# Reordering VectorE's work around four hand-overs to TensorE in a two-layer decoder trunk

### What does this kernel compute?

```python
for l in range(DEPTH):                                   # DEPTH = 2
    mod = (silu(c) @ ada_w[l] + ada_b[l])                # six modulation parts of 1024
    sh1, sc1, gt1, sh2, sc2, gt2 = split(mod, 6)
    h = rms_norm(x, norm1_g[l]) * (1 + sc1) + sh1
    x = x + gt1 * token_mixer(h, ...)
    h = rms_norm(x, norm2_g[l]) * (1 + sc2) + sh2
    x = x + gt2 * conv_gated_mlp(h, ...)                 # w_up, 3-tap conv, silu(a) * b, w_down
return rms_norm(x, final_g)

def token_mixer(h, ...):
    proj = h @ w_in
    y_a = latent_attention(proj) @ w_out_mla             # 8 heads
    y_b = differential_attention(proj) @ w_out_diff      # 4 heads, two softmaxes each
    y_c = conv_module(proj) @ w_out_conv                 # 31-tap conv, layer norm, silu
    g = sigmoid(gate_in)                                 # three gates
    return (g[0] * y_a + g[1] * y_b + g[2] * y_c) @ w_o
```

### What does the change do?

It moves instructions in the programs of VectorE and TensorE, and removes or adds none:

- at step 14 VectorE computes `W` (the softmax weights of the fourth differential head) ahead of the low half of chunk 16, instead of behind it;
- at step 35 VectorE merges the output projection's two banks first, and then forms the low part of the last latent output (`oAL`), instead of the other way round;
- at step 38 VectorE forms the low parts `hL` of the last two pairs of the merged branches ahead of the low half of chunk 40, instead of behind it (step 37 keeps its order);
- ScalarE still copies the rows of the last modulation part at step 59, but TensorE collects them after chunk 60 instead of chunk 59, and VectorE adds the bias a step later.

```diff
-ADA_REDUCE_AT = {12: 0, 29: 1, 39: 2, UP + 4 * UP_LOOPS: 3}
+ADA_EVICT_AT = {12: 0, 29: 1, 39: 2, UP + 4 * UP_LOOPS: 3}
+ADA_REDUCE_AT = {12: 0, 29: 1, 39: 2, UP + 4 * UP_LOOPS + 1: 3}
...
             def ada_evict_at(l, n):
 
-                q = ADA_REDUCE_AT.get(n)
+                q = ADA_EVICT_AT.get(n)
...
+            def latent_low(l, p):
+
+                dve.wait_ge(o_hi, l * 4 + p + 1)
+                dve.tensor_tensor(oAL[:, p, :], OB[:, 0:T], oAH[:, p, :].bitcast(F32), ALU.subtract).then_inc(ob_read, 1)
+
+            def merged_low(l, n):
+
+                for i in range(2 * (n - WO + 2), 2 * (n - WO + 2) + 2):
+                    dve.wait_ge(m_hi, l * 4 + i + 1)
+                    dve.scalar_tensor_tensor(flat(hL[:, 2 * i:2 * i + 2, :]), flat(buf[:, 2 * i:2 * i + 2, :]), 0.5,
+                                             flat(hH[:, 2 * i:2 * i + 2, :]).bitcast(F32), ALU.mult,
+                                             ALU.subtract).then_inc(m_lo, 1)
+
             def mixer_step(l, n):
+                if n == MLA + 1:
+                    weights(l, SCORES_AT[n - 1])
                 if n < OUTS:
                     low(l, n + 2)
...
-                if n - 1 in SCORES_AT:
+                if n - 1 in SCORES_AT and n != MLA + 1:
                     weights(l, SCORES_AT[n - 1])
...
-                if n in VALUES_AT and VALUES_AT[n][1] == "M":
-                    use = VALUES_AT[n]
-                    p = int(use[2])
-                    dve.wait_ge(o_hi, l * 4 + p + 1)
-                    dve.tensor_tensor(oAL[:, p, :], OB[:, 0:T], oAH[:, p, :].bitcast(F32),
-                                      ALU.subtract).then_inc(ob_read, 1)
+                if n in VALUES_AT and VALUES_AT[n][1] == "M" and n < OUTS:
+                    latent_low(l, int(VALUES_AT[n][2]))
...
+                    if n in VALUES_AT:
+                        latent_low(l, int(VALUES_AT[n][2]))
+                    if n == WO - 1:
+                        merged_low(l, n)
                     low(l, n + 2)
-                if n >= WO - 2:
-                    for i in range(2 * (n - WO + 2), 2 * (n - WO + 2) + 2):
-                        dve.wait_ge(m_hi, l * 4 + i + 1)
-                        dve.scalar_tensor_tensor(flat(hL[:, 2 * i:2 * i + 2, :]), flat(buf[:, 2 * i:2 * i + 2, :]), 0.5,
-                                                 flat(hH[:, 2 * i:2 * i + 2, :]).bitcast(F32), ALU.mult,
-                                                 ALU.subtract).then_inc(m_lo, 1)
+                    if n == WO - 2:
+                        merged_low(l, n)
```

### Where does the old version spend its time?

The page is one execution under the profiler, slowest core; times in us unless marked ns, Lnnn a source line. Parts: engine busy times, 40 slices in busy tenths (PEclk is TensorE's granted clock), DMA queues, the critical chain, the costliest instruction groups (busy, mean ns, idle before and its releaser), DMA issues.

```text
span 993.5 us, 18813 instructions
## 1 busy us (share of the span) xinstructions
PE 965.8 (97%) x7795; PEld 909.8 (92%) x7795; DVE 760.6 (77%) x1138; ACT 519.6 (52%) x728; POOL 18.1 (2%) x23
## 2 busy tenths in 40 slices
PE   5999999999999999999999999999999999999997
PEld 3799899999888999999989989999988899999997
DVE  3459899976686788889885799999658578888734
ACT  3384456557345566654255644665744455565432
POOL 5000000000000000000000000000000000000001
PEclk9899999999999999999999999999999999999999
DMA  9976364556693556957994534444769445555551
GB/s 315 325 236 218 106 196 154 190 188 234 233 335 128 171 182 199 339 170 276 395 335 128 168 105 136 152 132 136 237 229 356 155 150 190 170 185 171 197 170 43
DMA packets 140979, 202.05 MB, mean 203 GB/s; under 512 B 3416, under 2 KB 114148, under 8 KB 140900
## 3 DMA queue, kind: packets, MB, share of 16 engines
q1 hardware_dynamic: 140564, 200.68, 60.2%
q10 hardware_dynamic: 336, 0.21, 0.1%
HBM read 199.83 MB, written 1.05 MB: 202 GB/s over the span
## 4 chain that ended last, share of the span: by engine, by line
PE 88%; DVE 7%; DMA 1%; issue 1%; ACT 1%; SPq 1%; DVEq 0%; ACTq 0%
PE PB L1460 19%; PE PB L1462 18%; PE PB L1461 18%; PE PB L1483 2%; PE SC L1460 2%; PE SC L1462 2%; PE SC L1461 2%; PE PB L1484 2%; PE PB L1485 2%; DVE wL L964 2%; DVE buf L1073 1%; PE MI L1413 1%; DMA ada_pre<-in_ada_w 1%; PE ST L1520 1%; PE OB L1462 1%
## 5 line engine op out<-in xcount | busy, mean ns | idle before, releaser
L1460 PE MATMUL PB<-hH,wH 128*128 128x256 f32 x1360 | 389.8, 287 | 0.0
L964 DVE TENSOR_TENSOR wL<-raw,wH 128x2048 fp32r<-128x2048 f32 (+3 forms) x152 | 323.2, 2127 | 85.6 <-ACT wH L676 81.3
L1462 PE MATMUL PB<-hH,wL 128*128 128x256 f32 x1360 | 384.8, 283 | 0.0
L1461 PE MATMUL PB<-hL,wH 128*128 128x256 f32 x1360 | 384.7, 283 | 0.0
L676 ACT ACTIVATE wH<-raw 128x2048 fp32r<-128x2048 f32 (+3 forms) x152 | 268.4, 1782 | 118.4 <-DMA raw<-in_w_down 53.1
L1460 PEld LDWEIGHTS PB<-hH,wH 128*128 128x128 f32 x1360 | 260.6, 192 | 6.9 <-issue 6.6
L1461 PEld LDWEIGHTS PB<-hL,wH 128*128 128x128 f32 x1360 | 260.7, 192 | 0.8 <-issue 0.7
L1462 PEld LDWEIGHTS PB<-hH,wL 128*128 128x128 f32 x1360 | 260.6, 192 | 0.0
L1073 DVE SCALAR_TENSOR_TENSOR buf<-G,vec,buf 128x256 f32<-128x256 f32 x240 | 98.2, 479 | 0.3
L1262 DVE SCALAR_TENSOR_TENSOR ups<-PB,vec,ups 128x254 f32<-128x254 f32 (+1 forms) x176 | 72.7, 475 | 19.7 <-ACT ups L835 19.6
L835 ACT ACTIVATE ups<-PB,vec 128x256 f32<-128x256 f32 x88 | 44.9, 561 | 27.5 <-PE PB L1462 19.8
(11 more groups left out here) (282 smaller groups left out, 1690.6 us busy)
## 6 DMA issues: line engine op xcount, KB each, us to landing
raw<-in_w_in SPq DMA_DIRECT2D x48, 1024.0 KB, 5.4
raw<-in_w_up SPq DMA_DIRECT2D x44, 1024.0 KB, 5.1
ada<-in_ada_w SPq DMA_DIRECT2D x40, 1024.0 KB, 8.6
raw<-in_w_down SPq DMA_DIRECT2D x22, 1024.0 KB, 5.0
ada_pre<-in_ada_w SPq DMA_DIRECT2D x8, 1024.0 KB, 13.5
raw<-in_w_o SPq DMA_DIRECT2D x8, 1024.0 KB, 8.5
raw<-in_w_out_diff SPq DMA_DIRECT2D x4, 1024.0 KB, 5.5
raw<-in_w_out_conv SPq DMA_DIRECT2D x4, 1024.0 KB, 6.7
```

Of the source, the lines that this page charges most:

```text
L964: dve.tensor_tensor(wL[s][:, 0:size], raw[s][:, 0:size], wH[s][:, 0:size].bitcast(F32), ALU.subtract).then_inc(w_lo[s], 1)
L1460: pe.matmul(out, a, xh(k), start=first and k == 0, stop=False, skip_group_check=True)
L1461: pe.matmul(out, a, xl(k), start=False, stop=False, skip_group_check=True)
L1462: ins = pe.matmul(out, b, xh(k), start=False, stop=last and k == kt - 1, skip_group_check=True)
```

### How long did it take before?

| what | value |
|---|---|
| time of the profiled execution, and its span | 995.31 us, 993.5 us |
| TensorE matmul busy | 965.8 us (97% of the span), granted clock 0.992 of full |
| VectorE busy | 760.6 us (77%) |
| ScalarE busy | 519.6 us (52%) |
| chain of work that ended last | TensorE 88%, VectorE 7%, the rest 1% or less each |

### What was expected?

The prediction took TensorE, busy for 97% of the span, to bound the kernel. Its terms, 2.8 + 1.2 + 1.0 + 0.4 = 5.4 us, gave 990.1 us, 8 times in 10 between 988.6 and 992.8.

### Did it help?

Faster: a run takes 0.76% less time than it did.

The kernel takes 988.02 us (median of four executions, 987.68 to 988.55) where the kernel before, run beside it, takes 995.79 us (994.81 to 996.46): a ratio of 0.9924, with a 95% interval of 0.991 to 0.9938.

What follows compares the result with a forecast made beforehand.

Steps and rivals of the forecast that it cites:

- the stop for hL: At the w_o projection: a 2.9 us wait for hL, nearly all won by putting hL before the low half, 2.8 us.
- these four places: Once per layer, where TensorE's wait ends: hL 2.8, merges 1.2, modulation rows 1.0, W 0.4 us, over both layers.
- the merges, put second: PB banks, waited for 1.3 us behind the low part of an attention output, are free in time with merges first: 1.2 us.
- the delayed low half of chunk 40: Behind hL at w_o: it belongs to the chunk after, a whole chunk of products away, so both 1.4 us waits fit.
- The strongest way to the other side: Delayed low halves become new waits, 1.6 and 1.3 us in both layers, nothing back: 1001.3 us; chance of slower 0.03.
- W, the softmax weights: Of a 1.3 us wait little returns, since low half and W take 3.88 us in either order: 0.4 us, mostly transposes.
- only idle gaps can be won: TensorE is busy for 97% of the span, so reordering VectorE matters only where TensorE's wait ends on VectorE.
- modulation rows: Rows that cost 1.1 us of waiting are long ready if collected a chunk later: 1.0 us.

### Why was the prediction right in direction and too small?

The main cause of the measured outcome: TensorE is busy nearly all through, and the change takes away stops at which it waited for VectorE or ScalarE, at four places in each layer. Measured on TensorE from an instruction ahead of each place to one behind it, these places shrink by 7.18 us together, which is the whole difference of the two profiled spans (993.5 and 986.3 us); in a second profile of the changed kernel they shrink by 7.22 us. The largest is the stop for hL, the low parts of the merged branches, ahead of the w_o projection: 3.42 us. Put in alone, that swap shortened the same two places by 3.36 us.

The forecast named these four places, with the largest and the smallest right (the merges, put second, came third), and the reasons for each:

- That the delayed low half of chunk 40 has a whole chunk of time was right: no wait for it appears. The strongest way to the other side, delayed low halves as new waits, came true only at chunk 16, as a wait of 1.0 us within a place that still got shorter.
- That W, the softmax weights, gives little back, because low half and W take the same time in either order, was right for layer 1: 0.29 us came back of a stop of about 1.5 us, and the chunk behind it now waits 1.0 us for the low half. In layer 0 it gave as much, 0.30 us, by luck and for another reason: there a stop of 0.30 us, for which the view of waits (the sums of TensorE's idle time by what ended it) has no row, went as a whole. With W moved alone, and with W and the merges, the gains are the same within 0.03 us for each layer.
- The step that failed is the size of the terms: the forecast held that only idle gaps can be won, took the idle time of the view of waits as the most that a stop can cost, and stayed a little below it (2.8, 1.2 and 1.0 us for hL, merges and modulation rows). They gave 3.42, 1.45 and 1.72 us. Together with W (0.4 forecast, 0.59 measured) that is 1.8 us too little, and puts the forecast's 990.1 us at 988.3 us.

Why an idle row is too small is read from the starts of the products. TensorE's products of 256 columns start 0.12 us apart, but each is recorded with 0.28 us, and idle time counts from the end of the last record. So a row leaves out 0.28 - 0.12 = 0.16 us that are lost all the same. The first product behind a stop is slow too: the next starts 0.22 us after it, 0.10 us later than in a running row. A stop of 1.43 us by its row thus costs about 1.43 + 0.16 + 0.10 = 1.69 us; 1.64 to 1.74 us were measured. A stop made longer excludes a loss in proportion to the row: with one more VectorE instruction ahead of hL the stop in layer 0 grew by 2.45 us, the first products behind it started at the same distances as behind the short stop, and with the 1.5 us that a stretch at half the clock cost taken off, the place lost 2.5 us more, where a loss in proportion asks for 2.8. This agrees with the Trainium skill, page "Perfetto Trace Analysis", section "Identifying the Most-Contended Engine", which warns that TensorE's busy share says little about how near it is to its limit, because its instructions are pipelined. The two traces agree: from the first scores to the additions of the last down projection TensorE's busy time fell by 1.4 us (885.4 to 883.9 us) with the same number of products, so that a part of what was won had stood in the busy time and not in the idle rows.

For the modulation rows the same holds with another shape: from the last product ahead of the collecting products to the first behind them 1.74 us passed before and 0.93 us after, 0.81 us less, where the row had 0.55 us. For the merges it hardly does: their stop stands behind products of 512 columns, and there 0.70 us were won with a row of 0.63 us. Of what was won at the merges in layer 1 (0.78 us), 0.10 us are scatter of the kernel before: its stretch there took 13.97 us in this profile and 13.87 us in three of the four kernels that also have the old order of the merges.

The last 0.3 us, from 988.3 to 988.02 us, and the difference between the two comparisons of the whole change (7.8 and 6.6 us between medians) lie within the scatter of executions. A stop can cost more than its place: in one execution of the kernel with only the hL swap, the 1.3 us stop at W was followed by 3 us at about half the clock, which cost 1.5 us. How often this happens in the kernel before, and at which stops, wasn't settled; with W moved alone, two of ten executions still lay 1.5 us or more above the median, and one execution of the changed kernel was 1.7 us late before any of these places.

### What carries over to other kernels?

Price a stop of a saturated TensorE by the distance between the starts of the products around it, less the usual distance, and not by its idle row: here a stop behind products of 256 columns was worth about 0.26 us more than its row, and one behind products of 512 columns less than 0.1 us more. Where two pieces of work on a feeding engine are swapped, look for the next thing that TensorE needs behind the first; if it is the second piece, little comes back (W in layer 1: 0.3 of 1.5 us), and if it has a whole chunk of time, all of it does (hL). Parts of 1 us are below the scatter of executions of a kernel of 1 ms, but marks on the bounding engine in one trace of each kernel tell them apart to within some 0.1 us.

### What did the runs show of the hardware that was not expected?

- TensorE's granted clock fell from full to half (2.4 to 1.2 GHz) behind single stops in an otherwise full row of products: behind the 3.9 us stop at hL in both layers, once about 1 us after the products had started again and once with the first of them, for some 3 us each, which cost 1.4 to 1.5 us each time; and once behind a stop of 1.3 us. Stops of 1.4 us at hL were followed by the full clock in every profile here that has them.
- At half the clock products of 256 columns started 0.21 us apart, at full clock 0.12 us. The Trainium skill, page "TensorE: Matmul & The Clock Gate", section "Back-to-back issue gap", gives the spacing of isolated products as columns over 1.2 GHz at the lower level, and columns over 2.4 GHz and 2.5 ns at the upper; an estimate from that page is 213 and 109 ns. The trace agrees at the lower level and is 0.01 us longer at the upper.
